# Transposing activations by DMA instead of on TensorE in a hybrid encoder layer

### Which function is being tuned?

```python
def layer(x, conv_buf, h0, attend, norm_mix, w_in, ...):
    xn = rms_norm(x, norm_mix)
    proj = xn @ w_in                                  # 1024 -> 2560
    u, g, q, k, v = jnp.split(proj, splits, axis=-1)  # 512 each
    uc, conv_new = causal_conv(u, conv_buf, conv_w, conv_b)
    h, h_last = rg_lru(uc, h0, lru_wa, lru_ba, lru_wx, lru_bx, lru_lambda)
    y_lru = jax.nn.gelu(g) * h
    y_att = attend(q, k, v)                           # chunks of 64, own and 8 before, 8 heads of 64
    mix = jnp.concatenate([rms_norm(y_lru, norm_lru_out), rms_norm(y_att, norm_attn_out)], axis=-1) @ w_out
    x = x + mix
    xn = rms_norm(x, norm_ffn)
    x = x + (jax.nn.silu(xn @ w_gate) * (xn @ w_up)) @ w_down   # 1024 -> 2816 -> 1024
    return x, conv_new, h_last, k, v
```

### What was edited?

The transposes of `xsb` for both norms and of `yab` leave TensorE, and the copies of their results out of PSUM leave ScalarE and VectorE. In their place ScalarE issues one `dma_start_transpose` for each block, from SBUF to SBUF, straight into `actT` or `ffnT`. Whoever used the result waits for the semaphore of that DMA (`wait_turned`, `wait_tA`), and so does whoever writes a buffer of `xsb` or `yab` again. `t1` is a slot earlier; `o`, `sq2` come a slot later after `tA`. The transposes of cached keys (`ck`, sample tile only) stay on TensorE.

```diff
-        put(14 + b, "t1", b)
+        put(13 + b, "t1", b)
...
         put(s + 2, "tA", b)
-        put(s + 3, "o", b, 0)
-        put(s + 4 if prompt else s + 3, "o", b, 1)
-        put(s + 5, "sq2", b)
+        put(s + 4, "o", b, 0)
+        put(s + 5 if prompt else s + 4, "o", b, 1)
+        put(s + 6, "sq2", b)
         put(s + 7, "xs2", b)
         put(s + 8, "t2", b)
...
-                if kind in ("t1", "t2", "tA", "in", "v", "k", "ssl", "o", "ck"):
+                if kind in ("in", "v", "k", "ssl", "o", "ck"):
                     take_m((kind, p) + a, nbank)
...
+    xkind = {key: sum(k[0] in ("t1", "t2") and xturn[k] % 2 == xturn[key] % 2 for k in xorder[:i])
+             for i, key in enumerate(xorder)}
...
+        def wait_turned(e, key):
+
+            e.wait_ge(s_tr[xturn[key] % 2], 16 * (xkind[key] + 1))
+
+        def wait_tA(e, p, b):
+            n = BLK[p] + b
+            e.wait_ge(s_tA[b % 2], 16 * (sum((BLK[q] + c) < n and c % 2 == b % 2 for q in range(J) for c in range(tiles[q]["nb"])) + 1))
+
         def wait_xsb(e, key):
 
             i = xturn[key] - 2
             if i >= 0:
                 old = xorder[i]
-                if old[0] == "n3":
+                if old[0] in ("t1", "t2"):
+                    wait_turned(e, old)
+                elif old[0] == "n3":
...
                 if m == (8 if T["kind"] == "s" else 0):
                     for b in range(T["nb"]):
-                        wait_taken(pe, ("t1", p, b))
+                        wait_turned(pe, ("t1", p, b))
...
-                        if kind == "t1":
-                            transposes(("t1", p, a[0]), d_xs1, BLK[p] + a[0] + 1, T["nr"])
-                        elif kind == "in":
+                        if kind == "in":
...
-            def evict(key, dst, n, nr, b):
-
-                if b % 2 == 0:
-                    t = bank(key)
-                    wait_filled(a, key)
-                    a.activation(out=dst[:, :, b * 128:b * 128 + nr], in_=bf8(t)[:, 0:n, 0:nr],
-                                 func=AF.Copy).then_inc(m_taken[t], 1)
+            def turn(key, done, at, dst, nr, b):
+
+                q = xturn[key] % 2
+                a.wait_ge(done, at)
+                a.dma_start_transpose(out=dst[:, :, b * 128:b * 128 + nr], in_=xsb[0:nr, q, :]).then_inc(s_tr[q], 16)
+
+            def turn_y(p, T, b):
+                a.wait_ge(d_yab, BLK[p] + b + 1)
+                nr = T["nr"]
+                a.dma_start_transpose(out=actT[:, 4:8, b * 128:b * 128 + nr], in_=yab[0:nr, b % 2, :]).then_inc(s_tA[b % 2], 16)
```

More of the change, by code:

```diff
@@ L544, in build @@
         s_k, s_v, s_state, s_tail = sem("k"), sem("v"), sem("state"), sem("tail")
+        s_tr, s_tA = [sem("tr%d" % q) for q in range(2)], [sem("tA%d" % q) for q in range(2)]
         s_ck, s_cv = [sem("ck%d" % h) for h in range(2)], [sem("cv%d" % h) for h in range(2)]
@@ L649, in feed_forward @@
                         for b in range(nb):
-                            wait_taken(pe, ("t2", j, b))
+                            wait_turned(pe, ("t2", j, b))
                     if ck[0] == "g":
@@ L784, in attention @@
                     scores(p, T, u)
[L786 to L793, removed]
             def out(p, T, b, half):
@@ L801, in out @@
                 if half == 0:
-                    wait_taken(pe, ("tA", p, b))
+                    wait_tA(pe, p, b)
                 t = free(("o", p, b, half))
@@ L831, in _ @@
                             attention(p, T, a[0])
-                        elif kind == "tA":
-                            y_transposes(p, T, a[0])
                         elif kind == "o":
                             out(p, T, a[0], a[1])
-                        elif kind == "t2":
-                            transposes(("t2", p, a[0]), d_xs2, BLK[p] + a[0] + 1, T["nr"])
         @block.scalar
@@ L1010, in _ @@
                         elif kind == "t1":
-                            evict(("t1", p, x[0]), actT, 8, T["nr"], x[0])
+                            turn(("t1", p, x[0]), d_xs1, BLK[p] + x[0] + 1, actT, T["nr"], x[0])
                         elif kind == "in":
@@ L1035, in _ @@
                         elif kind == "tA":
-                            evict(("tA", p, x[0]), actT[:, 4:8, :], 4, T["nr"], x[0])
+                            turn_y(p, T, x[0])
                         elif kind == "sq2":
@@ L1041, in _ @@
                                 wait_ffilled(a, ("u", p - 1, NF - 1))
-                            evict(("t2", p, x[0]), ffnT, 8, T["nr"], x[0])
+                            turn(("t2", p, x[0]), d_xs2, BLK[p] + x[0] + 1, ffnT, T["nr"], x[0])
         @block.vector
@@ L1076, in scale @@
                                 scalar1=st[0:nr, rcol + b:rcol + b + 1], scalar2=None, op0=ALU.mult).then_inc(done, 1)
[L1078 to L1083, removed]
             def conv(p, T, c):
@@ L1174, in scale_y @@
                 if b >= 2:
-                    wait_filled(v, ("tA", p, b - 2))
+                    wait_tA(v, p, b - 2)
                 v.tensor_scalar(out=yab[0:nr, b % 2, :], in0=ya[0:nr, b, :], scalar1=st[0:nr, SCA + b:SCA + b + 1],
@@ L1201, in _ @@
                             scale(("t1", p, x[0]), R1, g_r1, BLK[p] + x[0] + 1, d_xs1, p % 2, T["nr"], x[0])
-                        elif kind == "t1":
-                            evict(("t1", p, x[0]), actT, 8, T["nr"], x[0])
                         elif kind == "conv":
```

### What does the profiler show before the change?

How to read it: one execution, slowest core, us unless ns; L and a number is a source line. 1 busy time by engine, 2 the same in 40 slices (tenths; PEclk the granted TensorE clock), 3 DMA queues, 4 the chain that set the end, 5 groups by cost and what they waited for, 6 DMA issues and landing times.

```text
span 3576.3 us, 58610 instructions; the slowest of 8 cores (3556.9 to 3576.3 us)
## 1 busy us (share of the span) xinstructions
PE 3103.4 (87%) x18394; PEld 1535.4 (43%) x18394; DVE 1512.8 (42%) x2368; ACT 1590.1 (44%) x2764; POOL 645.4 (18%) x1256
## 2 busy tenths in 40 slices
PE   0002699999999999999999999999999999999985
PEld 0001345454444444454544454544444454545443
DVE  1111453544445453535354444444353535354332
ACT  1223544453636263635544453636362635445241
POOL 1001211111212121212211121113121212122121
PEclk9999999999999999999999999999999999999997
DMA  6998253636464644446363636365445445363857
GB/s 175 288 275 276 62 163 98 203 98 206 137 186 130 193 131 150 146 135 195 104 209 110 208 99 208 109 193 154 151 155 165 149 134 185 111 202 110 237 185 221
DMA packets 196975, 594.37 MB, mean 166 GB/s; under 512 B 29304, under 2 KB 53888, under 8 KB 193608
## 3 DMA queue, kind: packets, MB, share of 16 engines
q1 hardware_dynamic: 179592, 522.38, 48.3%
q0 software_dynamic: 17088, 68.24, 5.3%
HBM read 522.30 MB, written 70.86 MB: 166 GB/s over the span
## 4 chain that ended last, share of the span: by engine, by line
PE 61%; DMA 8%; DVE 8%; issue 6%; ACT 5%; POOL 2%; SPq 0%; DVEq 0%; ACTq 0%; POOLq 0%
PE psF L656 18%; PE psF L672 17%; PE psM L807 6%; PE psM L690 6%; PE psM L702 4%; PE psM L740 3%; DMA y_prompt<-X 3%; DMA X<-x_prompt 2%; DVE tmp L1099 2%; DMA fw<-wsc 2%; PE psM L744 2%; PE psO L767 2%; DVE tmp L1124 1%; PE psM L639 1%; ACT tmp L942 1%
## 5 line engine op out<-in xcount | busy, mean ns | idle before, releaser
L656 PE MATMUL psF<-ffnT,fw 128*128 128x512 bf16 (+1 forms) x5984 | 1319.0, 371 | 34.2 <-DMA fw<-wsc 26.5
L656 PEld LDWEIGHTS psF<-ffnT,fw 128*128 128x128 bf16 x5984 | 561.8, 99 | 658.5 <-issue 45.5
L672 PE MATMUL psF<-fw,hT 128*128 128x512 bf16 (+1 forms) x2860 | 657.4, 381 | 3.5 <-DMA fw<-wsc 2.3
L690 PE MATMUL psM<-actT,mw 128*128 128x512 bf16 (+1 forms) x2176 | 492.2, 370 | 4.0 <-ACT gbuf L887 1.9
L672 PEld LDWEIGHTS psF<-fw,hT 128*128 128x128 bf16 (+1 forms) x2860 | 277.4, 98 | 323.1 <-issue 13.2
L971 ACT ACTIVATE pT<-psM 128x512 bf16<-128x512 f32 x560 | 299.5, 597 | 256.9 <-PE psM L744 245.0
L848 ACT ACTIVATE scr<-psF 128x512 f32<-128x512 f32 (+1 forms) x374 | 213.8, 572 | 402.3 <-PE psF L656 400.3
L639 PE MATMUL psM<-ident,xsb 128*128 128x128 bf16 (+1 forms) x1104 | 85.4, 221 | 348.9 <-DVE xsb L1075 346.8
L1053 DVE SCALAR_TENSOR_TENSOR scr<-scr,psF 128x512 f32<-128x512 f32 (+1 forms) x374 | 245.2, 656 | 243.4 <-ACT scr L848 243.2
L1057 DVE SCALAR_TENSOR_TENSOR hT<-scr,psF 128x512 bf16<-128x512 f32 (+1 forms) x374 | 247.0, 660 | 218.5 <-PE psF L656 183.6
L690 PEld LDWEIGHTS psM<-actT,mw 128*128 128x128 bf16 x2176 | 206.3, 98 | 253.6 <-issue 15.1
(11 more groups left out here) (139 smaller groups left out, 3175.2 us busy)
## 6 DMA issues: line engine op xcount, KB each, us to landing
fw<-wsc SPq DMA_DIRECT2D x544, 512.0 KB, 5.0
mw<-wsc SPq DMA_DIRECT2D x248, 512.0 KB, 4.6
X<-x_prompt SPq DMA_DIRECT2D x64, 512.0 KB, 8.1
y_prompt<-X POOLq DMA_DIRECT2D x64, 512.0 KB, 7.9
wsc<-hT POOLq DMA_DIRECT2D x24, 1024.0 KB, 11.2
X<-w_in SPq DMA_DIRECT2D x6, 2048.0 KB, 17.3
X<-w_gate SPq DMA_DIRECT2D x11, 1024.0 KB, 15.1
X<-w_up SPq DMA_DIRECT2D x11, 1024.0 KB, 19.0
```

The lines of the kernel that those rows point to most:

```text
L656: i = pe.matmul(psF[t][:, TS], lhsT=wv[:, s % 2, k, :], rhs=ffnT[:, k, TS], start=(k == 0), stop=(k == 7))
L672: i = pe.matmul(psF[t][0:nr, :], lhsT=hT[:, kf, b * 128:b * 128 + nr], rhs=wv[:, kf % 4, :], start=(kf == 0), stop=(kf == NF - 1))
L690: i = pe.matmul(psM[t][:, TS], lhsT=wv[:, m % 2, k, :], rhs=actT[:, k, TS], start=(k == 0), stop=(k == 7))
```

### How long did it take before?

| | |
|---|---|
| time, median of 3 runs | 3574.29 us (3564.98 to 4145.03) |
| the profiled execution's own time | 3577.85 us |
| its span, slowest core | 3576.3 us (all cores 3556.9 to 3576.3) |
| TensorE (PE) busy | 3103.4 us, 87% |
| VectorE (DVE) busy | 1512.8 us, 42% |
| ScalarE (ACT) busy | 1590.1 us, 44% |
| GpSimd (POOL) busy | 645.4 us, 18% |
| PE in the stretch 440 to 3330 us | 2836.17 of 2890.00 us |
| transposes of `xsb` (L639) | 1104 instructions, 85.4 us busy |
| transposes of `yab` (L791) | 260 instructions, 25.0 us busy |
| granted TensorE clock, mean | 0.988 of full speed |

### What was predicted before the run?

TensorE was taken to bound the kernel between fill and drain, so only its own work or new waits ahead of it count: 3574 - 72 + 113 + 20 = 3635 us, range 3545 to 3790 us.

### Faster or slower?

Slower: a run takes 8.6% more time than it did.

The changed kernel takes 3875.17 us (median of 4, 3872.15 to 4247.51), the kernel before 3569.64 us on the same chips. The ratio is 1.0856, interval 1.0819 to 1.0894: slower by 8.6%. Runs in which one die had a low clock, such as the highest here, took longer whatever the kernel; they are left out of all ratios, and of the times given for the kernel with four buffers.

What follows compares the result with a forecast made beforehand.

Steps and rivals of the forecast that it cites:

- What TensorE saves, 72 us: On TensorE: 130 groups of eight transposes leave, 57 us, and 65 groups of four, 15 us: 72 us gained.
- The chain of the first norm's turns: First norm: with two xsb buffers squares wait for landed turns; TensorE waits 7.5 us in each of 15 tiles, 113 us.
- The landing time of 4 us: Transposing DMAs: 4 us estimated for 256 KB, from 5.0 us for a 512 KB load; each microsecond moves 45 us in all.
- The path of the wait: First norm: TensorE wants the last block's turn at 1443.6 less 1.8, it lands at 1449.3; 113 us over 15 tiles.
- Both should hide it: Second norm with seven slots, attention output with two of about 4 us each: both should hide the landing time.
- Fill and drain, 20 us: Start and end of the kernel, with little work beside the transposing DMAs: about 20 us more lost.
- The issue on ACT: On ACT: a long issue, or a slow transposing path, could bring 3800 us; no chance of its own given.
- The way to 3545 us: First norm: landing in about 2 us leaves about 40 us of waits against 72 gained; faster by over 2% had 0.08.

### Why was the prediction wrong?

I forecast 3635 us (3545 to 3790), with slower the likelier side; the kernel took 3875.17 us. The main cause of the loss is that a transposing DMA (a turn, below) lands late while weight loads are in flight, and TensorE waits for it. With the weight loads cut to 64 of 2048 columns, and no other change, the changed kernel took 3563.45 us instead of 3875.17; the same cut brought the kernel before only from 3559.90 to 3524.94 us.

- **What TensorE saves, 72 us: plausible as a size, not measured by itself.** Eight transposes of a block delayed the next matmuls by 0.44 us. With the weight loads cut in both kernels, TensorE was busy 40.8 us less with the turns (3051.9 against 3092.7), at a lower mean clock, 0.980 against 0.992. Brought to the same clock the difference would be about 78 us, which is my estimate from these four numbers.
- **The chain of the first norm's turns: right.** I had two `xsb` buffers making the turns of one tile follow each other. With the weight loads cut, where each turn lands in 3.0 to 3.1 us, four of them lasted 13 us and TensorE waited 55 us in 15 tiles, 3.7 us a tile; my sum gives some 4.8 us a tile at 3.1 us.
- **The landing time of 4 us: the term that was mis-sized.** I took it from the 5.0 us of a plain 512 KB load, a median over stages with different traffic. A turn of 256 KB is 1056 packets of about 250 bytes. With the weight loads cut it landed in 3.1 us; beside the loads of a burst it took 9.7 us before the projection and 15.5 us before the feed-forward. TensorE's waits for the first norm came to 179 us, less 16 us of older waits that went, not 113. With that norm alone back on TensorE the kernel took 3640.40 us, so it carries some 225 of the 306 us.
- **The path of the wait: in part overlooked.** I had it all at the first projection. Only 55 us stood there; 124 us stood in the feed-forward, because ACT, held in order behind the landing turn, did not empty its bank.
- **"Both should hide it", for the second norm and the attention output: wrong.** They cost waits of 61 and 58 us. The seven slots that the second norm has are slots of feed-forward down work of 1.73 us, 12 us in all, and a turn issued just after four loads of projection weights and the first of eight feed-forward loads took 15.5. The two slots of the attention output were not 4 us each at the end of a tile: one turn landed after 5.54 us, where TensorE had work for 4.2. With the weight loads cut the same two waits were 7 and 14 us.
- **The clock: left out.** TensorE was granted its full 2.4 GHz nearly throughout before (mean 0.988); after, the mean of the slowest core was 0.950. Behind waits of 5.3 and 4.8 us in one tile, eight matmuls took 3.2 and 3.6 us instead of 1.89, at a granted clock of 0.59 and 0.50, where 0.50 is the level of 1.2 GHz. Between the changed kernel with full and with cut weight loads the busy time differs by 75.2 us for the same 17094 instructions. The Trainium skill, TensorE: Matmul & The Clock Gate, in the section on the clock gate, has the clock at 1.2 GHz after idle time and at 2.4 GHz when busy, and the rows agree with that.
- **Fill and drain, 20 us: about right.** The first projection began 14.5 us later (353.8 against 339.3 us) and the first feed-forward matmul 28.8 us later (473.3 against 444.5). No run separates the drain.
- **The rivals.** The issue on ACT, 1.23 us as a median, was not what cost: it is the same with the weight loads cut. Nor was it the wait of ACT for a landed turn in itself: with four buffers for the first norm in place of two, TensorE's wait for an unemptied feed-forward bank went from 129.9 to 6.6 us, the four turns still took 21 us, and the kernel was no faster (ratio 1.0881 to the kernel before, against 1.0856). ACT was then held by the issues themselves, two of 6.03 and 5.15 us in one tile, so a kernel that leaves ACT wholly free was not run. The way to 3545 us, with a landing in 2 us, left the 20 us of fill out of its sum; with them it ends at about 3562.

The sum in the two profiled executions: idle time of TensorE 472.9 to 747.2 us, busy 3103.4 to 3127.1 us, together 298.0 us. In the changed kernel 237.4 us of the idle time and 75.2 us of the busy time go when the weight loads are cut.

Why the two streams share so badly is shown only in part. The Trainium skill, DMA: Bandwidth & Descriptors, in the section on queues, rings and completion order, has each DMA engine take turns between queues a packet at a time, a packet holding several descriptors. The recorded packets neither confirm nor refute that. In the 15 us of one late turn its 1056 packets stood beside 892 of the weights, nearly one for one, but in the 10 us of another beside 689; with weight loads split in four it was 1056 beside 2214, with about the same bytes per microsecond, which agrees only if the recorded packets are smaller pieces that go out together. The kernel with split loads took 3871.71 us (3609.03 without turns), so smaller loads are no remedy here. The Trainium skill, Advanced Engine Details and Errata, in the section on the X-bar transpose, calls transposing DMAs on trn2 as fast as plain ones. The trace agrees where little else is in flight (256 KB landed in 3.1 us with the weight loads cut, a plain 256 KB weight load in 3.9 as a median in the kernel before) and differs beside a burst, where weight loads of 512 KB landed in 8.9 us and the turn of 256 KB in 15.5.

### What carries over to other kernels?

A DMA put in place of work on an engine has the landing time of the stage it is issued in, so look up which loads go out just before it and beside it, not the median over the kernel. Here the moments when activations must be transposed were the ones when ring buffers came free and the loads burst. Issuing the transposing DMA that much earlier, or holding the loads back, would have to come first before 0.44 us of TensorE time is worth giving up; no run here tries either. And where TensorE is the bound, price a new wait with the matmuls that run at the lower clock after it: here another third on top of the idle time (75.2 beside 237.4 us).

### What did the runs show that I had not expected?

- Three transposing DMAs of the same size in one tile landed in 9.7, 4.5 and 3.1 us, and the last one before them in 15.5. What I found to differ in the trace is the loads in flight.
- Overlapping the transposing DMAs of the first norm, with four buffers, gained nothing. Side by side they landed after 12 to 14 us as a median, and two of their issues on ACT grew from 1.2 to 5 and 6 us.
- Weight loads hid their own traffic well (30 us of waits in the kernel before), and cutting them to 64 of 2048 columns gave that kernel just 1%; the same cut gave the changed kernel 8%, where something on the path shared their engines.
- Splitting each weight load in four, at the same bytes, cost the kernel before 1.2% by itself.
